# Indexer key pages of a decoder step: two of each four sequences loaded from the GpSimd queue

### Which function is being tuned?

```python
def indexer_scores(qi, wi, ki):
    dots = jnp.einsum('nqhd,nkd->nqhk', qi, ki).astype(F32) * IDX_DIM ** -0.5
    return jnp.einsum('nqh,nqhk->nqk', wi.astype(F32) * IDX_HEADS ** -0.5, jax.nn.relu(dots))

def dsa_step(q, kv_new, qi, ki, wi, kv_pool, kidx_pool, page_table, tab):
    ...
    ki_past = kidx_pool[page_table].reshape(n_b, past, IDX_DIM)
    ki_all = jnp.concatenate([ki_past, ki.astype(ki_past.dtype)], axis=1)
    q_pos = past + jnp.arange(l_new)
    idx, valid = select_keys(indexer_scores(qi, wi, ki_all), q_pos, topk)
    ...
```

### What was edited?

Which engine issues the pages.

`pages.load` takes the engine that issues. SP loads the pages of sequences 0 and 1 in the first stage and of 4 and 5 in the second; GpSimd loads those of 2 and 3, and of 6 and 7. Each engine that loads pages first waits for the page table.

```diff
--- before.py
+++ after.py
@@ -1881,15 +1881,15 @@
         (self.table_in,) = add_sems(nc, "is_table_in")
         self.loaded = add_sems(nc, *(f"is_loaded{n}" for n in range(N_SEQ)))
 
-    def load(self, sp, sequences):
+    def load(self, eng, sequences):
         if 0 in sequences:
-            sp.dma_start(self.table[:, :], self.S.d["page_table"].rearrange("n (a g) -> a (n g)", a=1)).then_inc(self.table_in, 16)
-            sp.wait_ge(self.table_in, 16)
+            eng.dma_start(self.table[:, :], self.S.d["page_table"].rearrange("n (a g) -> a (n g)", a=1)).then_inc(self.table_in, 16)
+        eng.wait_ge(self.table_in, 16)
         pool_keys = self.S.d["cache_dsa_kidx"][0]
         for n in sequences:
             for g in range(N_PAGES):
-                page = sp.value_load(self.table[0:1, n * N_PAGES + g:n * N_PAGES + g + 1], min_val=0, max_val=pool_keys.shape[0] - 1)
-                sp.dma_start(self.keys[:, n, g, :], pool_keys[bass.ds(page, 1)].rearrange("a s d -> s (a d)")).then_inc(self.loaded[n], 16)
+                page = eng.value_load(self.table[0:1, n * N_PAGES + g:n * N_PAGES + g + 1], min_val=0, max_val=pool_keys.shape[0] - 1)
+                eng.dma_start(self.keys[:, n, g, :], pool_keys[bass.ds(page, 1)].rearrange("a s d -> s (a d)")).then_inc(self.loaded[n], 16)
 
 
 class IndexWeights:
@@ -1930,7 +1930,7 @@
             sp.dma_start(W.raw[:, :, 0, 0:KW], w[:, :, IK:IK + KW]).then_inc(last_in, 16)
             sp.dma_start(W.raw[:, :, 0, LR_AT:M], w[:, :, CLR:CLR + GLA_RANK]).then_inc(last_in, 16)
             sp.dma_start(S.x_spill, S.xT).then_inc(spilled, 16)
-            pages.load(sp, range(0, 4))
+            pages.load(sp, range(0, 2))
             sp.wait_ge(turned, QT + 1)
             sp.dma_start(ikT[DH:P, :], ikT[0:DH, :]).then_inc(doubled, 16)
             sp.wait_ge(rows_kept, QT + 1)
@@ -1943,6 +1943,7 @@
         @block.gpsimd
         def _(pool):
             pool.memset(W.raw[:, :, 0, KW:LR_AT], 0.0).then_inc(gap_zeroed, 1)
+            pages.load(pool, range(2, 4))
 
         @block.tensor
         def _(pe):
@@ -2034,7 +2035,11 @@
         def _(sp):
 
             sp.dma_start(tri[:, :], S.c["tri"]).then_inc(loaded, 16)
-            pages.load(sp, range(4, N_SEQ))
+            pages.load(sp, range(4, 6))
+
+        @block.gpsimd
+        def _(pool):
+            pages.load(pool, range(6, N_SEQ))
 
         @block.tensor
         def _(pe):
```

### Where does the old version spend its time?

One profiled execution on the slowest core, in us unless ns is written; L12 is line 12 of the kernel. 1 busy time (PEld: TensorE's weight loads), 2 busy tenths in 40 slices (PEclk: granted clock), 3 DMA queues, 4 the chain that ended last, 5 costly groups with the idle time before them and its releaser, 6 DMA issues. The chain is left out here.

```text
span 3550.0 us, 49028 instructions
## 1 busy us (share of the span) xinstructions
PE 3130.3 (88%) x20157; PEld 2891.3 (81%) x20157; DVE 1665.9 (47%) x2392; ACT 914.0 (26%) x1421; POOL 111.4 (3%) x50
## 2 busy tenths in 40 slices
PE   6899759799999999995898444789979999999999
PEld 5898747599999999983898343656649999999998
DVE  3299334543323323435998694643224332332332
ACT  3146124433201111223111412245313321111110
POOL 0022100000000000000211000000000000000000
PEclk8999869899999999996999555889879999999999
DMA  4437162121111111121210001050452111111111
GB/s 139 117 117 263 60 177 99 50 90 48 47 44 45 44 45 47 42 79 23 54 47 19 7 7 43 1 168 13 148 169 96 48 42 47 47 40 49 45 41 70
DMA packets 281082, 246.43 MB, mean 69 GB/s; under 512 B 29553, under 2 KB 252754, under 8 KB 278874
## 3 DMA queue, kind: packets, MB, share of 16 engines
q1 hardware_dynamic: 270337, 211.81, 19.7%
q10 hardware_dynamic: 10618, 32.90, 2.7%
HBM read 216.09 MB, written 62.44 MB: 78 GB/s over the span
## 5 line engine op out<-in xcount | busy, mean ns | idle before, releaser
L234 PE MATMUL ps<-h_given,w_parts_given 128*128 128x352 f32 x6048 | 979.8, 324 | 0.0
L234 PEld LDWEIGHTS ps<-h_given,w_parts_given 128*128 128x128 f32 x6048 | 979.0, 188 | 0.0
L234 PE MATMUL ps<-hidden_ffn,w_parts_given 128*128 128x352 f32 x4176 | 686.1, 327 | 20.4 <-DVE w_parts_given L210 20.4
L234 PEld LDWEIGHTS ps<-hidden_ffn,w_parts_given 128*128 128x128 f32 x4176 | 684.3, 190 | 21.4 <-issue 21.4
L210 DVE TENSOR_TENSOR w_parts_given<-w_given,w_parts_given 128x1024 fp32r<-128x1024 f32 (+2 forms) x154 | 181.9, 1181 | 626.4 <-ACT w_parts_given L206 626.4
L206 ACT ACTIVATE w_parts_given<-w_given 128x1024 fp32r<-128x1024 f32 (+2 forms) x154 | 158.0, 1026 | 915.7 <-PE ps L234 871.6
L1759 DVE TENSOR_TENSOR home<-home,ps 128x1056 f32<-128x1056 f32 (+1 forms) x64 | 80.3, 1254 | 431.8 <-PE ps L234 408.4
L234 PE MATMUL ps<-h_given,w_parts_cd 128*128 128x352 f32 x1152 | 189.2, 327 | 10.3 <-POOL w_parts_cd L210 10.3
L234 PEld LDWEIGHTS ps<-h_given,w_parts_cd 128*128 128x128 f32 x1152 | 188.9, 191 | 10.4 <-issue 10.4
L2214 DVE MATCH_REPLACE8 work<-best,work 128x1024 f32<-128x1024 f32 (+2 forms) x192 | 165.4, 864 | 0.0
L737 DVE SCALAR_TENSOR_TENSOR yT<-uT,taps,yT 128x1024 f32<-128x1024 f32 x120 | 155.1, 1292 | 0.0
(11 more groups left out here) (414 smaller groups left out, 3511.2 us busy)
## 6 DMA issues: line engine op xcount, KB each, us to landing
kv_early<-in_cache_dsa_kv SPq DMA_DIRECT2D x92, 256.0 KB, 3.0
w_given<-in_w_ffn_gate SPq DMA_DIRECT2D x44, 512.0 KB, 3.8
w_given<-in_w_ffn_up SPq DMA_DIRECT2D x44, 512.0 KB, 3.8
w_given<-in_w_ffn_down SPq DMA_DIRECT2D x32, 448.0 KB, 3.6
w_cd<-in_w_in_cd SPq DMA_DIRECT2D x20, 512.0 KB, 3.9
w_qk<-in_w_in_ab SPq DMA_DIRECT2D x18, 512.0 KB, 4.7
kv_late<-in_cache_dsa_kv SPq DMA_DIRECT2D x36, 256.0 KB, 3.1
x_spill<-home SPq DMA_DIRECT2D x2, 4224.0 KB, 13.6
```

The costliest lines, as they stand in the source:

```text
L234: last = pe.matmul(S.ps[:, j * 1536 + at:j * 1536 + at + size], w[:, k, j, :], x[:, k, t:t + size], start=k == 0 and n == 0, stop=k == kt ...
```

### What were the times without the change?

| | before |
|---|---|
| median of 3 runs | 3552.47 us (3541.81 to 3552.69) |
| profiled execution's own time | 3551.79 us |
| its span | 3550.0 us |
| TensorE, busy share of the span | 88% |
| VectorE, busy share of the span | 47% |
| ScalarE, busy share of the span | 26% |
| GpSimd, busy share of the span | 3% |
| stage `index_products` | from about 1555 to 1610 us of the span |
| stage `index_scores_prompt` | from about 1610 to 1647 us |

### What happened to the run time?

Run time stayed within half a per cent, down by 0.35%.

| | before | after |
|---|---|---|
| median | 3543.8 us (6 runs, 3541.81 to 3552.69) | 3534.1 us (6 runs, 3532.23 to 3535.68) |
| ratio after to before | | 0.9965, 95% interval 0.9952 to 0.9979 |
| span of the profiled execution | 3550.0 us | 3530.9 us |
| GpSimd, busy share of the span | 3% (50 instructions) | 4% (82 instructions) |

By the ratio the change makes the kernel 0.35% faster, which is 12.4 us of 3543.8, with an interval of 7.4 to 17.0 us. The medians are 9.7 us apart: four of the six runs before lie near 3543 us and two near 3552.6, and the median stands among the four. Runs of one kernel differ by some 10 us (before: 3541.81 to 3552.69), so the two spans alone, 19.1 us apart, overstate the gain.

The account below looks back on a forecast made before the run. The prediction took SP's list of 32 page loads to end two stages; halving it would gain 7.0 and 9.9 us, at most 16.9 (3535.6 us). Allowing for a slower GpSimd, it forecast 14.5 us gained, 3538 us, range 3528 to 3558.

Parts of the forecast that it names:

- SP's last three DMAs run 7.0 us earlier: First stage: SP ends its 16 pages at 1587.5, waits for the transposes until 1598.2, then issues its last three 7.0 us earlier.
- VectorE becomes its end, 9.9 us fall away: Second stage: SP is through about 19 us after the start, VectorE's 26.8 us become the end, saving 9.9 us.
- Both gains reach the end in full: Behind both stages: the matmuls move up in full, so at most 16.9 us are gained, 3535.6 us.
- GpSimd needs 1.5 times SP's time for a page, 1.65 us, with a little lost: Page loads in both stages: GpSimd takes 1.5 times SP's 1.10 us, a little lost in the second; 14.5 us gained.
- the three of SP's steps that would have cost 32 us: Page loads in both stages: GpSimd needs 3.3 us a page, stages end 15 and 17 us later, about 3585 us.
- The 2.4 us taken off: Second stage: the little expected to be lost to GpSimd's slower pages, leaving 14.5 us of at most 16.9.
- the plain sum, 16.9 us: Both stages: 7.0 us from the first and 9.9 from the second, the most the change could gain, 3535.6 us.
- The limits that were set for it, 2.0 and 1.68 us: The most GpSimd may take for each of its 16 pages: 2.0 us in the first stage, 1.68 in the second.
- The rival that GpSimd can issue only while VectorE rests: Second stage: GpSimd's pages start near 1636.92, end at 1654.5, losing 7 us; no change overall, 3552 us, chance about 0.25.
- The level: Whole kernel: the forecast time itself, 3538 us, range 3528 to 3558.

### Why the prediction came out right, and where a step of it was off

**The main cause.** The gain is the shorter list of page loads in front of the end of two stages. A page costs SP 1.10 us to issue, and 32 of them held up the end of each stage: in the first, three DMAs stood behind the list, in the second VectorE was done 10.4 us before the next stage began. With 16 pages on each of two queues the two stages take 76.2 and 74.8 us in two traces, where they took 92.0 and 91.4 us: 15.3 to 17.2 us less, by the pairing. The time agrees: 12.4 us less in one comparison (interval 7.4 to 17.0) and 19.5 in another (13.5 to 25.2). With the split in the first stage alone the kernel gained 7.5 us (3.9 to 10.6), with the split in the second alone 13.8 us (8.9 to 19.2), and with all 32 pages of a stage on GpSimd it lost 5.0 us. So what counts is that each queue's list is short, not which engine issues it.

**First stage: SP's last three DMAs run 7.0 us earlier. Right.** Counted from the stage's first instruction, the first of them moved from 49.9 us to 43.8 and, in a second trace, to 42.8: 6.1 and 7.1 us. In the trace with 6.1 the first product of the stage took 14.42 us for 13.23, at a mean granted clock of 0.81 for 0.89, and it ended as the first page was issued, so the pages have no part in it.

**Second stage: VectorE becomes its end, 9.9 us fall away. Right.** The stage took 27.5 and 27.2 us with the change, where it took 37.2 and 36.5: 9.0 to 10.0 us less by the pairing, and VectorE's idle time ahead of the next stage fell from 10.40 to 0.39 us.

**Both gains reach the end in full. Right, to some 4 us.** Nothing behind the two stages takes them back: from the end of the third stage to the end of the span the traces show 1862.4 and 1865.0 us without the change, 1866.0 and 1862.8 us with it.

**GpSimd needs 1.5 times SP's time for a page, 1.65 us, with a little lost. Off in size.** It needs 1.14 us, nearly as little as SP; the three of SP's steps that would have cost 32 us were far off. The 2.4 us taken off for this in the second stage were not lost; by the plain sum, 16.9 us, the forecast gain would have been nearer to the 15.3 to 17.2 us of the stages. The limits that were set for it, 2.0 and 1.68 us, were the ones that mattered, and both held. What the sum had no term for is the drain of 2.6 to 2.8 us behind GpSimd's 16 pages; it cost nothing only because they were through 15 and 8 us before the stages' ends.

**The rival that GpSimd can issue only while VectorE rests. Not seen.** In the second stage VectorE is busy 22.1 of 27.5 us, and GpSimd still issued a page every 1.14 us from 1603.73 on; a single step was longer, 1.46 us, from 1609.46 to 1610.92. A step of 1.51 us stands in the first stage too, from 1570.28 to 1571.79, where VectorE runs nothing, so VectorE need not be the cause. VectorE's weighted sums in the second stage (`scalar_tensor_tensor`) read two operands in SBUF. The Trainium skill, GPSIMD Engine Reference, Key points, says that GpSimd contends with such instructions of VectorE for SBUF; this trace shows 0.3 us of it at most.

A narrower lock may show, without a cost. The second stage also has six long `tensor_scalar` of VectorE, a faster kind: 0.75 us for 1024 elements, where a `scalar_tensor_tensor` takes 1.31. The Trainium skill, SBUF — State Buffer, Who interferes with whom, tells of a full lock between GpSimd and VectorE's instructions in a mode that uses two ports, which `tensor_scalar` can enter. Beside one of them, from 1614.49 to 1615.11, GpSimd's DMA instruction took 0.87 us for 0.53 and ended 0.11 us after it. Three more, of 0.57 to 0.64 us, in this trace, the second one of the changed kernel and the one with all pages on GpSimd, ended 0.12 us after a `tensor_scalar`. Of the 160 pages that GpSimd issued in the five traces only these four and the first of each trace (0.68 us) took more than 0.54 us. The step to the next page stayed 1.14 us each time. That the lock is the cause is not shown.

**The level. Off by the base.** The predicted 3538 us was taken off 3552.47 us, a median of three runs; over more runs the kernel before has medians of 3543.8 and 3548.2 us. The forecast gain of 14.5 us lies in the intervals of both comparisons, the time of 3534.1 us in the stated range. That 3538 came within 4 us of it is partly luck: against the medians of 3543.8 and 3534.1 us the base was 8.7 us too high and the gain 4.8 us too large, and the two errors in part offset each other.

**What was not in the prediction** is the 5.4 us by which the third stage was shorter in the first trace of the changed kernel. It is no part of the change: a second trace of the same kernel has it at 40.3 us, and with the split in the first stage alone, where the second is as long as before, it took 34.8.

### What carries over to other kernels?

Where the last instructions of a stage stand behind a list of small DMAs in one queue, count the list: number of issues times the step from one to the next, here 32 times 1.10 us, against what the other engines need. A second, idle queue halves it, and it need only be as quick as the time left to it; here moving the whole list gained nothing. Leave a queue on GpSimd some slack at the end of the stage, since behind its last DMA 3.0 us passed before the next stage began.

### What did the runs show of the hardware?

- GpSimd issued DMAs of 32 KB with an address from a register every 1.14 us, SP every 1.10 us. The Trainium skill, DMA: Bandwidth & Descriptors, Issuing engine by pattern, calls the queues of SP and ScalarE generally faster; for the step between issues the difference here is 4%.
- At the end of a stage in which it had issued DMAs, GpSimd drained for 2.6 to 3.3 us, where the stages without them among these three show 0.03 to 0.05 us; behind stages in which it computes, elsewhere in the kernel, such a drain takes 3.7 to 4.2 us. With 16 pages this was over by 1589.4 and 1624.0 in the trace of the changed kernel, 13 and 6 us before the stages' ends; with 32 it was on the path.
- The third stage, the same program in all eight traces, took 34.8 us in two and 39.4 to 41.1 in six. The granted clock went with it: 0.79 over the stage in the short ones and 0.63 to 0.67 in the long, that is, the clock stood at 1.2 GHz for some 14 us of a short one and 27 to 30 us of a long one, at 2.4 GHz for the rest. A busy TensorE ahead of it did not prevent the long one (a granted clock of 0.97 in the stage before, 0.67 in it), a rest of 19.3 us not the short one, and a rest of 9.4 us stood ahead of both lengths in the same kernel. What decides between the two lengths is open.
- The first of the three stages began between 1546.10 and 1555.32 us in the eight traces, though nothing ahead of it differs in the kernels. A difference of two single spans below some 10 us says little; the lengths of the stages that were changed say more.
